# A decoder layer on eight cores: low parts of the later weights move from GpSimd to VectorE, their rounding to ScalarE

## The chip, the cores and the metric

The kernel runs on the eight cores of one Trainium2 chip. Each core computes 128 of the 1024 output rows from its own rotated copy of the input; the cores exchange nothing. The time of a run is that of the slowest core, in device microseconds (us). The engines are TensorE (PE in the rows; PEld is its weight load), VectorE (DVE), ScalarE (ACT), GpSimd (POOL) and SyncE (SP), which issues nearly all loads.

## The reference

One layer of a decoder trunk in float32, of width 1024, with 1024 tokens:

```python
h = rmsnorm(x, mix_norm_g)
dq, dk, dv, sq, sk, sv, gcols = jnp.split(h @ w_in, SPLIT_POINTS, axis=-1)
o_diff = diff_attention(dq, dk, dv, lam, ...)     # 8 heads, two 64-wide softmax maps per head
o_dil = dilated_mixer(sq, sk, sv)                 # 3 groups x 4 heads of 128
g_diff, g_dil = jnp.split(sigmoid(gcols + b_gate), 2, axis=-1)
x = x + (g_diff * (o_diff @ w_branch_diff) + g_dil * (o_dil @ w_branch_dil)) @ w_out
...                                               # cross-attention into 256 memory tokens
a, b = jnp.split(rmsnorm(x, ffn_norm_g) @ w_up, 2, axis=-1)
x = x + (gelu(causal_dwconv(a, conv_w, conv_b)) * b) @ w_down
return rmsnorm(x, final_norm_g)
```

In a differential head the two maps are softmaxes of the head's two query and key halves, and the output weighs the values by p0 - lam * p1.

## The kernel before

Weights come as tiles of 128 x 1024 numbers (512 KB) in one stream, into a ring of 5 buffers (`raw`) and, from the branch projections on, of 16 (`tail_raw`). The products that need the most precision for their time are made in three passes of rounded numbers: a weight tile is split into a high part `w_hi` (rounded to fp32r, a format that TensorE multiplies in fewer passes) and a low part `w_lo` (the tile less its high part), and hi x hi, hi x lo and lo x hi are added up. Other weights are multiplied as full float32 (`project_own`, `project_pair`).

24 tiles are split in this way (`SPLIT_TILES`): 4 key and 4 value tiles of the dilated branch (numbers 0 to 7), then for each pair of differential heads four: key of the even head, value of the even head, value of the odd head, key of the odd head (numbers 8 to 23). `w_hi` and `w_lo` have 4 places, so a tile can be rounded when TensorE is done with the tile four numbers before it. GpSimd's `split` rounds and subtracts in this order; only the roundings of tiles 0 and 1 are ScalarE's (`by_act`). TensorE waits for `ready(i)`, a count of subtracted tiles, and so does SP before it refills a ring buffer (`fill_ring`).

A differential head on TensorE is, in order: `project(("k", h, 0))`, the first half of the keys (24 matmuls of 512 columns); the queries; `project(("k", h, 1))` with the transposes of the head before between its matmuls; at even heads `diff_out(h - 1)`; `pair_values(0)`, half of the values (48 matmuls of 256 columns); the scores of the head and of its two halo rows; `pair_values(1)`. Then the next head begins with its key projection. VectorE's list for a head is written out by hand: `take_keys`, `turn_halo`, `q_lo`, `take_keys` for the second half, the bias of the next slope, `take_values(h, 0)`, the maxima over the scores, after ScalarE's exponentials the two maps' scaling and difference, `take_values(h, 1)`, and last the scaling of the halo rows `df_ph`. `take_values(h, i)` waits for the end of `pair_values(i)`. Each engine runs its list in order, so whatever stands in front of an instruction delays it.

The feed-forward part runs over 22 tiles `f`: TensorE projects the pair (a, b) of tile f, and three tiles later multiplies the gated result with the down projection's tile, again in three passes (`d_hi`, `d_lo`, `m_hi`, `m_lo`; 6 matmuls of 512 columns). ScalarE rounds `d_hi` two tiles ahead, GpSimd subtracts `d_lo`; VectorE takes the pair out of PSUM, convolves, forms the product `mm` and its low part `m_lo`. `d_hi` and `d_lo` have 4 places. SP refills a down tile's buffer when `d_ready` says that its low part is there.

Of the kernel before, what the change touches and what calls it, by code (L numbers as in the profile page):

```python
# [101 lines left out]
def diff_tile(kind, h):  # L102

    return W_DIFF + 6 * (h // 2) + {"k": (0, 4), "q": (1, 5), "v": (2, 3)}[kind][h % 2]
# [58 lines left out]

WARM = 5

BY_ACT = 2

TURN_BLOCK = 32
PARTS = P // TURN_BLOCK
# [115 lines left out]
def trunk_layer(nc, x, mem, w_stream, columns, ident, lambdas, final_gain, bias_diff, bias_diff_halo, bias_dil, bias_dil_halo, out):  # L285
# [4 lines left out]
    with ExitStack() as ctx:  # L290
# [3 lines left out]
        def sem(name):  # L294
            return ctx.enter_context(nc.semaphore(name))
# [42 lines left out]
        def view(at, n):  # L338
# [76 lines left out]
        const_in, cols_in, idn_in, const_ok, warm = sem("const_in"), sem("cols_in"), sem("idn_in"), sem("const_ok"), sem("warm")  # L415
        w_in = [sem(f"w_in{i}") for i in range(RAW)]
        tail_in = [sem(f"tail_in{i}") for i in range(TAIL_RAW)]
        w_rounded, w_rounded_act, w_ready = (
            sem(n) for n in ("w_rounded", "w_rounded_act", "w_ready"))
        k_rounded, k_ready, q_rounded = (sem(n) for n in ("k_rounded", "k_ready", "q_rounded"))  # L420
        wk_first, wk_in = sem("wk_first"), [sem(f"wk_in{i}") for i in range(2)]
        xt_full, xt_free = sem("xt_full"), sem("xt_free")
# [65 lines left out]
        def down_tile(f):  # L488
            return raw_tile(FF_TILE["down", f]).rearrange("p k e -> p (k e)")
# [15 lines left out]
        def loaded(n):  # L505

            if n < W_TAIL:
                return arrived(RING_AT["w", n])
            return tail_in[(n - W_TAIL) % TAIL_RAW], 16 * ((n - W_TAIL) // TAIL_RAW + 1)

        def by_act(i):

            return i < BY_ACT

        def rounded(i):

            if by_act(i):
                return w_rounded_act, i + 1
            return w_rounded, sum(not by_act(j) for j in range(i + 1))

        def ready(i):

            return w_ready, i + 1

        def by_part(queries):
# [156 lines left out]
        def _(pool):  # L682
# [76 lines left out]
            for k in range(1, NK):  # L759
                copy_own(k)  # L760
            root(x_rt, x_ms, 1, x_root)
            for i, n in enumerate(SPLIT_TILES):
                split(n)
                if i == SPLIT_NO[dil_tile("k", 0, DIL_H - 1)]:
                    clear_queries()
                    dil_tables()
# [3 lines left out]
            root(sub_rt, sub_ms, 1, sub_root)  # L770
            for i in range(2):
                root(st_rt[i], st_ms, i + 1, st_root)
            for f in range(FF_T):
                n = FF_TILE["down", f]
                pool.wait_ge(*loaded(n))
                pool.wait_ge(d_rounded, f + 1)
                pool.tensor_tensor(d_lo[:, f % DOWN_SPLIT, :], down_tile(f), d_hi[:, f % DOWN_SPLIT, :].bitcast(F32),  # L777
                                   ALU.subtract).then_inc(d_ready, 1)
            root(fin_rt, fin_stat, 1, fin_stat)


# [574 lines left out]
        def _(dve):  # L1356
# [267 lines left out]
            def turn_halo(h):  # L1624
# [5 lines left out]
                for i in range(PARTS):  # L1630
                    part = slice(i * TURN_BLOCK, (i + 1) * TURN_BLOCK)
                    dve.transpose(df_aT[part, :, OWN:], df_ph[part].rearrange("p (b q) -> p b q", b=NB)[:, :, part]).then_inc(df_turned, 1)

            for h in range(DIFF_H):
                def next_slope():

                    if h:
                        dve.wait_ge(diff_table, 2 * h)
                        dve.tensor_scalar(df_bias, df_bias, 0.5, None, ALU.mult).then_inc(diff_table, 1)
                        dve.tensor_scalar(df_bias_h, df_bias_h, 0.5, None, ALU.mult).then_inc(diff_table, 1)  # L1640
                        return
                    dve.wait_ge(diff_table_in, 32)
                    dve.tensor_scalar(df_bias.rearrange("p (r c i) -> p r c i", r=4, c=2), by_block(df_raw), 0.5, None,
                                      ALU.mult).then_inc(diff_table, 1)
                    dve.wait_ge(diff_table, 1)
                    dve.tensor_scalar(df_bias_h.rearrange("p (r c i) -> p r c i", r=4, c=2), by_block(df_raw_h), 0.5, None,
                                      ALU.mult).then_inc(diff_table, 1)

                take_keys([(("k", h, 0), slice(0, HALF), slice(0, HALF))])
                if h:  # L1650
                    turn_halo(h - 1)
                if h == 0:
                    for r in range(4):
                        take_weighed(r)
                key = ("q", h)
                dve.wait_ge(q_rounded, h + 1)
                for m in range(2):
                    rows, at = halo_place(m)
                    dve.scalar_tensor_tensor(by_part(qh_lo)[at], halo_of(key, rows), DIFF_SCALE, by_part(qh_hi)[at].bitcast(F32),
                                             ALU.mult, ALU.subtract)  # L1660
                dve.scalar_tensor_tensor(q_lo[:, :], pj(key, Q), DIFF_SCALE, q_hi[:, :].bitcast(F32), ALU.mult,
                                         ALU.subtract).then_inc(pj_free, 1)
                take_keys([(("k", h, 1), slice(HALF, S), slice(HALF, S))])
                next_slope()
                take_values(h, 0)
                dve.wait_ge(diff_table, 2 * h + 2)

                def halo_max(i):
                    key = ("h", h, i)
                    at = slice(i * HALF, (i + 1) * HALF)  # L1670
                    dve.wait_ge(pj_ready, FILL[key] + 1)
                    dve.tensor_tensor_reduce(df_ph[:, at], pj(key, HALF), df_bias_h[:, at], 1.0, -3e38, ALU.add, ALU.max,
                                             mxh[:, i:i + 1]).then_inc(pj_free, 1)

                halo_max(0)
                for m in range(2):
                    dve.wait_ge(df_s, 2 * h + m + 1)
                    dve.tensor_tensor_reduce(df_p[m], banks(SC + 2 * m, S), df_bias, 1.0, -3e38, ALU.add, ALU.max,
                                             mx[:, m:m + 1]).then_inc(df_max, 1)
                dve.wait_ge(df_max, 2 * h + 2)  # L1680
                dve.tensor_scalar(nm, mx, -1.0, None, ALU.mult).then_inc(df_neg, 1)  # L1681
                halo_max(1)
                dve.wait_ge(pj_free, FILL["h", h, 1] + 1)
                dve.tensor_reduce(mh, mxh[:, 0:2], AX_X, ALU.max).then_inc(df_hmax, 1)
                dve.wait_ge(df_hmax, h + 1)
                dve.tensor_scalar(nmh, mh, -1.0, None, ALU.mult).then_inc(df_neg, 1)

                dve.wait_ge(df_exp, 3 * h + 2)
                dve.reciprocal(rd, den).then_inc(df_rec, 1)
                dve.wait_ge(df_rec, 2 * h + 1)  # L1690
                dve.tensor_scalar(coef, rd[:, 1:2], neglam, None, ALU.mult).then_inc(df_coef, 1)
                dve.tensor_scalar(df_p[0], df_p[0], rd[:, 0:1], None, ALU.mult).then_inc(df_scaled, 1)
                dve.wait_ge(df_coef, h + 1)
                dve.wait_ge(df_scaled, h + 1)
                dve.scalar_tensor_tensor(df_a, df_p[1], coef, df_p[0], ALU.mult, ALU.add).then_inc(df_comb, 1)
                dve.wait_ge(df_exp, 3 * h + 3)
                dve.reciprocal(rdh, denh).then_inc(df_rec, 1)
                take_values(h, 1)
                dve.wait_ge(df_rec, 2 * h + 2)
                dve.tensor_scalar(df_ph, df_ph, rdh, sign, ALU.mult, ALU.mult).then_inc(df_halo, 1)  # L1700

            turn_halo(DIFF_H - 1)
            for j in range(2 * NK):
# [114 lines left out]
            def split_gated(f):  # L1818
                dve.wait_ge(m_rounded, f + 1)
                dve.tensor_tensor(m_lo[:, f % 3, :], mm[:, f % 3, :], m_hi[:, f % 3, :].bitcast(F32),  # L1820
                                  ALU.subtract).then_inc(m_ready, 1)

            for f in range(FF_T):
                take_two(("b", f), ab[:, f % 3], over(rstd[:, 1, :], 2), ALU.mult)
                if f:
                    gated(f - 1)
                dve.wait_ge(conv0, f + 1)
                for tap, done in ((1, conv1), (2, conv2)):
                    w_tap = col[:, C_CONVW + tap * FF_T + f:C_CONVW + tap * FF_T + f + 1]
                    dve.scalar_tensor_tensor(cv[:, f % 3, :], ab[:, f % 3, 0, tap:tap + OWN], w_tap, cv[:, f % 3, :],  # L1830
                                             ALU.mult, ALU.add).then_inc(done, 1)
                    if tap == 1:
                        dve.wait_ge(conv1, f + 1)
                if f:
                    split_gated(f - 1)
            gated(FF_T - 1)
            split_gated(FF_T - 1)

# [12 lines left out]
        def _(act):  # L1851
# [219 lines left out]
            for h in range(DIFF_H):  # L2071
                copies = diff_copies(h - 1) if h else []
                if h:
                    keys_over([] if h % 2 else [lambda: diff_out(h - 2)], [(("k", h, 0), slice(0, HALF))])
                key = ("q", h)
                act.wait_ge(pj_ready, FILL[key] + 1)
                for m in range(2):
# [15 lines left out]
                                   accum_out=den[:, m:m + 1]).then_inc(df_exp, 1)  # L2093
                act.wait_ge(df_neg, 2 * h + 2)
                act.activation(df_ph, df_ph, ACT.Exp, bias=nmh, accum_out=denh).then_inc(df_exp, 1)

            diff_out(DIFF_H - 2)
            for copy in diff_copies(DIFF_H - 1):
# [177 lines left out]
```

## Time and profile before

| | |
|---|---|
| median of 3 runs | 710.38 us (705.82 to 725.07) |
| profiled execution | 706.58 us; span of its slowest core, core 1, 703.8 us |
| spans of the 8 cores | 696.7 to 703.8 us |
| TensorE busy | 687.5 us (98%) |
| weight loads | 635.2 us (90%) |
| VectorE busy | 334.0 us (47%) |
| ScalarE busy | 199.3 us (28%) |
| GpSimd busy | 166.3 us (24%) |
| chain that ended last | TensorE 89%, DMA 5%, VectorE 2% |

The span is the time from the first to the last instruction of the core; the execution's own time is 2.8 us longer. Busy time of TensorE counts matmuls from their issue to their modelled end. The differential heads lie at about 235 to 466 us of the span, the gates and the branch and output projections behind them until 540, the cross-attention until 586, the feed-forward part until the end.

### The profile page before, as it was taken

How to read it: one execution, taken by the hardware profiler on the slowest of the kernel's cores; microseconds unless marked ns; L12 is line 12 of the kernel's file. 1: busy time of each engine (PE TensorE's matmuls, PEld its weight loads, DVE VectorE, ACT ScalarE, POOL GpSimd, SP SyncE). 2: the span in 40 equal slices, each digit the busy share in tenths (PEclk: the TensorE clock that was granted, in tenths of full speed). 3: DMA queues.
4: the chain of work that ended last, by engine and by line, in shares of the span. 5: the costliest groups of instructions: out<-in, count | busy, mean ns of one | idle time of the engine just before them, and what ended most of it. 6: DMA issues, size and time to landing. Idle time of an engine off the chain costs nothing.

```text
span 703.8 us, 12248 instructions; the slowest of 8 cores (696.7 to 703.8 us)
## 1 busy us (share of the span) xinstructions
PE 687.5 (98%) x5103; PEld 635.2 (90%) x5103; DVE 334.0 (47%) x735; ACT 199.3 (28%) x429; POOL 166.3 (24%) x111
## 2 busy tenths in 40 slices
PE   8999999999999999999999999999999899999996
PEld 4999989999889988888888888889999799999995
DVE  0874322337572364463556445361222313777775
ACT  3872123432410032221213212121103114433342
POOL 0312500617001500610440060001000004454542
PEclk9999999999999999999999999999999979999999
DMA  8995899407266611253031030117999948899960
GB/s 230 328 317 192 268 285 252 169 1 211 60 186 239 216 38 40 77 163 120 1 121 34 28 110 10 31 61 210 285 317 322 319 167 283 261 309 324 322 204 30
DMA packets 44709, 125.65 MB, mean 179 GB/s; under 512 B 4208, under 2 KB 15344, under 8 KB 44144
## 3 DMA queue, kind: packets, MB, share of 16 engines
q1 hardware_dynamic: 41856, 116.49, 53.1%
q10 hardware_dynamic: 2800, 8.39, 3.3%
q8 instruction: 40, 0.66, 0.4%
q14 instruction: 13, 0.11, 0.0%
HBM read 118.05 MB, written 6.82 MB: 177 GB/s over the span
## 4 chain that ended last, share of the span: by engine, by line
PE 89%; DMA 5%; DVE 2%; issue 1%; ACT 1%; POOL 0%; SPq 0%; DVEq 0%; POOLq 0%; ACTq 0%
PE ps L1246 18%; PE ps L824 9%; PE ps L917 4%; PE ps L916 4%; PE ps L918 4%; PE ps L806 4%; PE ps L808 4%; PE ps L807 4%; DMA raw<-w_stream 4%; PE ps L999 3%; PE ps L873 3%; PE ps L929 3%; PE ps L838 3%; PE ps L1078 2%; PE ps L1099 2%; PE ps L1190 2%
## 5 line engine op out<-in xcount | busy, mean ns | idle before, releaser
L1246 PEld LDWEIGHTS ps<-xg,tail_raw 128*128 128x128 f32 x832 | 96.3, 190 | 1.4
L1246 PE MATMUL ps<-xg,tail_raw 128*128 128x130 f32 x832 | 97.2, 275 | 0.0
L694 POOL TENSOR_SCALAR w_hi<-raw 128x1024 fp32r<-128x1024 f32 x22 | 25.7, 1168 | 205.6 <-PE ps L918 120.0
L916 PE MATMUL ps<-w_hi,h_hi 128*128 128x256 f32 x256 | 72.7, 284 | 0.0
L917 PE MATMUL ps<-w_lo,h_hi 128*128 128x256 f32 x256 | 72.4, 283 | 0.0
L918 PE MATMUL ps<-w_hi,h_lo 128*128 128x256 f32 x256 | 72.4, 283 | 0.0
L824 PE MATMUL ps<-h_own,raw 128*128 128x130 f32 x576 | 67.9, 275 | 0.3 <-DVE gates L1706 0.3
L824 PEld LDWEIGHTS ps<-h_own,raw 128*128 128x128 f32 x576 | 66.6, 190 | 1.0 <-issue 0.5
L777 POOL TENSOR_TENSOR d_lo<-tail_raw,d_hi 128x1024 fp32r<-128x1024 f32 x22 | 52.9, 2405 | 48.3 <-ACT d_hi L2154 48.3
L696 POOL TENSOR_TENSOR w_lo<-raw,w_hi 128x1024 fp32r<-128x1024 f32 x24 | 59.3, 2472 | 7.1 <-ACT w_hi L1871 5.1
L1816 DVE TENSOR_TENSOR mm<-cv,ab 128x128 f32<-128x128 f32 x22 | 48.5, 2204 | 25.4 <-ACT cv L2147 25.4
L806 PE MATMUL ps<-h_hi,w_hi 128*128 128x512 f32 x128 | 53.0, 414 | 0.0
L808 PE MATMUL ps<-h_hi,w_lo 128*128 128x512 f32 x128 | 50.3, 393 | 0.0
L807 PE MATMUL ps<-h_lo,w_hi 128*128 128x512 f32 x128 | 50.0, 391 | 0.0
L917 PEld LDWEIGHTS ps<-w_lo,h_hi 128*128 128x128 f32 x256 | 48.6, 190 | 0.5
L916 PEld LDWEIGHTS ps<-w_hi,h_hi 128*128 128x128 f32 x256 | 48.6, 190 | 0.5
L918 PEld LDWEIGHTS ps<-w_hi,h_lo 128*128 128x128 f32 x256 | 48.6, 190 | 0.0
L1360 DVE TENSOR_TENSOR k_rows<-ps,rstd_x 128x512 f32<-128x512 f32 x16 | 11.1, 692 | 73.4 <-PE ps L808 73.4
L2092 ACT ACTIVATE attn<-attn,small 128x1024 f32<-128x1024 f32 x16 | 18.3, 1145 | 81.6 <-DVE small L1681 81.6
L700 POOL TENSOR_TENSOR small<-small,neg_half 66x2 f32<-66x2 f32 (+4 forms) x6 | 7.7, 1278 | 141.0 <-DVE small L1364 134.0
L873 PE MATMUL ps<-mn_f,raw 128*128 128x256 f32 x128 | 29.0, 381 | 1.9 <-DMA raw<-w_stream 1.9
L929 PE MATMUL ps<-raw,mn_f 128*128 128x128 f32 x256 | 29.8, 276 | 0.6 <-DMA raw<-w_stream 0.6
(279 smaller groups left out, 1361.8 us busy)
## 6 DMA issues: line engine op xcount, KB each, us to landing
tail_raw<-w_stream SPq DMA_DIRECT2D x102, 512.0 KB, 7.6
raw<-w_stream SPq DMA_DIRECT2D x81, 512.0 KB, 6.4
x_by_token<-xt_st ACTq DMA_DIRECT2D x8, 512.0 KB, 8.5
raw<-x_by_token SPq DMA_DIRECT2D x8, 512.0 KB, 6.4
attn<-x SPq DMA_DIRECT2D x6, 512.0 KB, 14.6
wk<-w_stream SPq DMA_DIRECT2D x8, 256.0 KB, 6.7
wk<-w_stream SPq DMA_DIRECT2D x4, 512.0 KB, 12.3
raw<-w_stream SPq DMA_DIRECT2D x6, 256.0 KB, 11.0
```

The source lines that it names most:

```text
L696: pool.tensor_tensor(lo, raw_tile(n), hi.bitcast(F32), ALU.subtract).then_inc(w_ready, 1)
L777: pool.tensor_tensor(d_lo[:, f % DOWN_SPLIT, :], down_tile(f), d_hi[:, f % DOWN_SPLIT, :].bitcast(F32), ALU.subtract).then_inc(d_ready, 1)
L806: pe.matmul(out_ap, w_hi[:, place, k, :], hi[:, k, cols], start=(k == 0), stop=False)
L807: pe.matmul(out_ap, w_hi[:, place, k, :], lo[:, k, cols], start=False, stop=False)
L808: last = pe.matmul(out_ap, w_lo[:, place, k, :], hi[:, k, cols], start=False, stop=(k == NK - 1))
L824: last = pe.matmul(pj(key, Q), raw_tile(n)[:, k, :], h_own[:, k, :], start=(k == 0), stop=(k == NK - 1))
L873: last = pe.matmul(pj(key, MEM), raw_tile(W_MEM + n)[:, k, :], mn_f[:, k, :], start=(k == 0), stop=(k == NK - 1))
L916: pe.matmul(out_ap, hi[:, k, tokens], w_hi[:, place, k, :], start=(k == 0), stop=False)
L917: pe.matmul(out_ap, hi[:, k, tokens], w_lo[:, place, k, :], start=False, stop=False)
L918: last = pe.matmul(out_ap, lo[:, k, tokens], w_hi[:, place, k, :], start=False, stop=(k == NK - 1))
L929: last = pe.matmul(pj(key, 2 * P)[:, i * P:(i + 1) * P], mn_f[:, k, j * P:(j + 1) * P], raw_tile(n)[:, k, :], start=(k == 0 and i == 0), s ...
L1246: last = pe.matmul(ps[:, pair_bank(key), j * Q:(j + 1) * Q], raw_tile(n)[:, k, :], source[:, k, :], start=(k == 0), stop=(k == NK - 1))
```

## The change

The roundings of split tiles 12 to 23 (keys and values of heads 2 to 7) go from GpSimd to ScalarE, and their subtractions to VectorE; GpSimd keeps tiles 0 to 11. The 22 subtractions of the down projection go from GpSimd to VectorE too. Tiles 12 and up get a count of their own, `w_ready_dve`.

```diff
-BY_ACT = 2
+BY_ACT, BY_DVE = 2, 12
@@ by_act, rounded, ready
-            return i < BY_ACT
+            return i < BY_ACT or i >= BY_DVE
...
+            if i >= BY_DVE:
+                return w_ready_dve, i - BY_DVE + 1
             return w_ready, i + 1
@@ GpSimd
-            for i, n in enumerate(SPLIT_TILES):
+            for i, n in enumerate(SPLIT_TILES[:BY_DVE]):
                 split(n)
...
-            for f in range(FF_T):
-                n = FF_TILE["down", f]
-                pool.wait_ge(*loaded(n))
-                pool.wait_ge(d_rounded, f + 1)
-                pool.tensor_tensor(d_lo[:, f % DOWN_SPLIT, :], down_tile(f), d_hi[:, f % DOWN_SPLIT, :].bitcast(F32),
-                                   ALU.subtract).then_inc(d_ready, 1)
@@ VectorE
+            def low_weights(n):
+                i = SPLIT_NO[n]
+                dve.wait_ge(*rounded(i))
+                dve.tensor_tensor(w_lo[:, i % SPLIT], raw_tile(n), w_hi[:, i % SPLIT].bitcast(F32), ALU.subtract).then_inc(w_ready_dve, 1)
...
                 if h:
                     turn_halo(h - 1)
+                if h and h % 2 == 0:
+                    for i in range(2):
+                        low_weights(diff_tile("v", h + i))
...
                 dve.tensor_scalar(df_ph, df_ph, rdh, sign, ALU.mult, ALU.mult).then_inc(df_halo, 1)
+                if 0 < h < DIFF_H - 1:
+                    low_weights(diff_tile("k", h // 2 * 2 + (1 if h % 2 == 0 else 2)))
...
+            def low_down(f):
+                dve.wait_ge(d_rounded, f + 1)
+                dve.tensor_tensor(d_lo[:, f % DOWN_SPLIT, :], down_tile(f), d_hi[:, f % DOWN_SPLIT, :].bitcast(F32),
+                                  ALU.subtract).then_inc(d_ready, 1)
...
                 if f:
                     split_gated(f - 1)
+                low_down(f)
             gated(FF_T - 1)
@@ ScalarE
+                if h and h % 2 == 0:
+                    for i in range(2):
+                        round_weights(SPLIT_NO[diff_tile("v", h + i)])
                 key = ("q", h)
...
                 act.activation(df_ph, df_ph, ACT.Exp, bias=nmh, accum_out=denh).then_inc(df_exp, 1)
+                if 0 < h < DIFF_H - 1:
+                    round_weights(SPLIT_NO[diff_tile("k", h // 2 * 2 + (1 if h % 2 == 0 else 2))])
```

VectorE at the end of head 1 and the start of head 2, before. Each row is a line of the program, the operation, what it writes and reads, its shape and, in brackets, the semaphores that it waits for: `pj_ready` counts finished products of TensorE, `df_exp` ScalarE's exponentials. The row with `attn<-ps,small 128x512` is `take_values(1, 1)`, the one behind it the scaling of `df_ph`; `k_rows` and `k_lo` are the next head's keys.

```order
L1692 TENSOR_SCALAR attn<-attn,small 128x1024
L1695 SCALAR_TENSOR_TENSOR attn<-attn,small 128x1024 [waits df_scaled,df_coef]
L1697 RECIPROCAL small<-small 128x1 [waits df_exp]
L1620 TENSOR_TENSOR attn<-ps,small 128x512 [waits pj_ready]
L1700 TENSOR_SCALAR attn<-attn,small 128x1024 [waits df_rec]
L1360 TENSOR_TENSOR k_rows<-ps,rstd_x 128x512 [waits pj_ready]
```

The same place in the changed kernel:

```order
L1696 TENSOR_SCALAR attn<-attn,small 128x1024
L1699 SCALAR_TENSOR_TENSOR attn<-attn,small 128x1024 [waits df_scaled,df_coef]
L1701 RECIPROCAL small<-small 128x1 [waits df_exp]
L1616 TENSOR_TENSOR attn<-ps,small 128x512 [waits pj_ready]
L1704 TENSOR_SCALAR attn<-attn,small 128x1024 [waits df_rec]
L1633 TENSOR_TENSOR w_lo<-raw,w_hi 128x1024 [waits w_rounded_act]
L1356 TENSOR_TENSOR k_rows<-ps,rstd_x 128x512 [waits pj_ready]
```

The low part `w_lo` of head 2's key tile is now the last instruction of head 1, behind `take_values` and the scaling, and in front of the keys of head 2.

VectorE in the feed-forward part, the last tiles of the changed kernel (`ab` is the pair taken from PSUM, `cv` the convolution; before, the rows with `d_lo` were GpSimd's and the others stood in the same order):

```order
L1731 TENSOR_TENSOR ab<-ps,rstd 128x260 [waits pj_ready]
L1822 TENSOR_TENSOR mm<-cv,ab 128x128 [waits m_ready,gelu_ok]
L1841 SCALAR_TENSOR_TENSOR cv<-ab,col,cv 128x128 [waits conv0]
L1841 SCALAR_TENSOR_TENSOR cv<-ab,col,cv 128x128 [waits conv1]
L1826 TENSOR_TENSOR m_lo<-mm,m_hi 128x128 [waits m_rounded]
L1831 TENSOR_TENSOR d_lo<-tail_raw,d_hi 128x1024 [waits d_rounded]
L1822 TENSOR_TENSOR mm<-cv,ab 128x128 [waits m_ready,gelu_ok]
L1826 TENSOR_TENSOR m_lo<-mm,m_hi 128x128 [waits m_rounded]
L1853 TENSOR_SCALAR small<-small 128x1 [waits fin_sq]
```

The low part of a down tile closes VectorE's work for each tile, and that of the last one stands in front of the last product `mm`.

## Rows read from the trace of the kernel before

**Rows 1.** Busy time in two stretches, core 1: from, to, length, engines, PEclk, DMA, GB/s.
```profile
244.00:460.00 216.00, 216.00 (x1419) 189.09 (x1419) 110.21 (x228) 48.26 (x103) 44.11 (x24) 1.00 0.20 65
590.00:694.00 104.00, 104.00 (x808) 99.02 (x808) 73.42 (x107) 41.54 (x85) 53.53 (x23) 1.00 0.82 264
```
**Rows 2.** Who waited for whom, TensorE, whole span: total, times, longest; the longest entry.
```profile
PE ps L838 <- DVE pxh L1793: 2.0, 1, 2.0
```
**Rows 3.** Timeline from head 1 to head 2: start, length, engine, instruction.
```profile
281.88 0.18 ACT L2095 ACTIVATION_READ_ACCUMULATOR attn<-attn,small 128x1 f32 x1
...
282.27 0.28 PE L918 MATMUL ps<-w_hi,h_lo 128*128 128x256 f32 x1
282.38 0.40 PE L806 MATMUL ps<-h_hi,w_hi 128*128 128x512 f32 x1
...
283.43 0.67 DVE L1620 TENSOR_TENSOR attn<-ps,small 128x512 f32<-128x512 f32 x1
...
284.02 0.87 DVE L1700 TENSOR_SCALAR attn<-attn,small 128x1024 f32<-128x1024 f32 x1
```
**Rows 4.** Timeline from head 2 to head 3.
```profile
314.84 0.40 PE L806 MATMUL ps<-h_hi,w_hi 128*128 128x512 f32 x1
...
316.48 0.80 DVE L1700 TENSOR_SCALAR attn<-attn,small 128x1024 f32<-128x1024 f32 x1
```
**Rows 5.** Low parts of the keys, one line's instructions in the heads: min/median/max ns.
```profile
L1370 DVE TENSOR_TENSOR k_lo<-k_rows,k_hi x14: 691/693/2810, 260.7 to 452.6; 128x512 fp32r<-128x512 f32 x14
```
**Rows 6.** Groups of instructions, ScalarE, 585 to 704 us: busy us, mean ns.
```profile
L2154 ACT ACTIVATE d_hi<-tail_raw 128x1024 fp32r<-128x1024 f32 x22 | 23.1, 1054 | 15.7 <-DMA tail_raw<-w_stream 10.7 <-PE ps L1347 4.9
```
**Rows 7.** Timeline of the first part of head 2.
```profile
290.67 0.64 ACT L1862 ACTIVATE k_hi<-k_rows 128x512 fp32r<-128x512 f32 x1 [3.15 <-DVE k_rows L1360]
...
292.07 1.83 DVE L1632 STREAM_TRANSPOSE attn<-attn 32x256 f32<-32x256 f32 x4
...
294.29 0.29 DVE L1661 SCALAR_TENSOR_TENSOR q_lo<-ps,q_hi 128x130 fp32r<-128x130 f32 x1
...
297.96 1.97 PE L1099 MATMUL ps<-attn 128*128 128x132 f32 x16
...
299.55 2.81 DVE L1370 TENSOR_TENSOR k_lo<-k_rows,k_hi 128x512 fp32r<-128x512 f32 x1 [0.70 <-ACT k_hi L1862]
```
**Rows 8.** Timeline of a feed-forward tile, and of the end of that part.
```profile
683.29 3.74 PE L1246 MATMUL ps<-xg,tail_raw 128*128 128x130 f32 x32
...
684.74 2.38 POOL L777 TENSOR_TENSOR d_lo<-tail_raw,d_hi 128x1024 fp32r<-128x1024 f32 x1 [2.54 <-ACT d_hi L2154]
684.83 2.44 DVE L1816 TENSOR_TENSOR mm<-cv,ab 128x128 f32<-128x128 f32 x1 [1.29 <-ACT cv L2147]
...
688.24 3.74 PE L1246 MATMUL ps<-xg,tail_raw 128*128 128x130 f32 x32
...
694.67 0.28 DVE L1820 TENSOR_TENSOR m_lo<-mm,m_hi 128x128 fp32r<-128x128 f32 x1
...
695.10 0.47 PE L1345 MATMUL ps<-d_hi,m_hi 128*128 128x512 f32 x1 [0.22 <-DVE m_lo L1820]
```
**Rows 9.** Busy time, core 1, behind the first waits of the cross-attention.
```profile
561.00:572.00 11.00, 9.63 (x46) 8.99 (x45) 2.94 (x8) 2.29 (x7) 0.00 (x0) 0.53 0.63 223
```
**Rows 10.** The same on core 3.
```profile
560.00:564.00 4.00, 3.55 (x18) 3.55 (x19) 1.29 (x3) 1.31 (x5) 0.00 (x0) 0.57 0.96 329
```
**Rows 11.** The same on core 5.
```profile
560.00:566.00 6.00, 4.63 (x37) 4.15 (x38) 2.37 (x7) 2.29 (x7) 0.00 (x0) 1.00 0.97 287
```
**Rows 12.** Core 7 at the end of the program.
```profile
691.00:692.00 1.00, 0.10 (x1) 0.00 (x0) 0.14 (x1) 0.82 (x4) 0.00 (x0) 1.00 0.00 0
693.00:694.00 1.00, 0.00 (x0) 0.00 (x0) 1.00 (x2) 0.00 (x0) 0.00 (x0) 0.75 0.00 0
```
**Rows 13.** Core 6 at the end of the program.
```profile
696.00:697.00 1.00, 0.50 (x3) 0.08 (x1) 0.00 (x0) 1.00 (x3) 0.00 (x0) 1.00 0.00 0
700.00:701.00 1.00, 0.00 (x0) 0.00 (x0) 0.00 (x0) 0.00 (x0) 0.00 (x0) 0.83 1.03 389
```

More of the change, by code:

```diff
@@ L417, in trunk_layer @@
         tail_in = [sem(f"tail_in{i}") for i in range(TAIL_RAW)]
-        w_rounded, w_rounded_act, w_ready = (
-            sem(n) for n in ("w_rounded", "w_rounded_act", "w_ready"))
+        w_rounded, w_rounded_act, w_ready, w_ready_dve = (
+            sem(n) for n in ("w_rounded", "w_rounded_act", "w_ready", "w_ready_dve"))
         k_rounded, k_ready, q_rounded = (sem(n) for n in ("k_rounded", "k_ready", "q_rounded"))
@@ L511, in by_act @@
         def by_act(i):
-            return i < BY_ACT
+            return i < BY_ACT or i >= BY_DVE
         def rounded(i):
             if by_act(i):
-                return w_rounded_act, i + 1
+                return w_rounded_act, sum(by_act(j) for j in range(i + 1))
             return w_rounded, sum(not by_act(j) for j in range(i + 1))
         def ready(i):
+            if i >= BY_DVE:
+                return w_ready_dve, i - BY_DVE + 1
             return w_ready, i + 1
```

## Prediction

> **What bounds the kernel now.** I read the two stages that the change touches as stretches first. Over 216 us of the differential heads TensorE is busy for all 216.00 us, and over 104 us of the feed-forward stage for all 104.00 us [rows 1]. The list of TensorE's waits holds nothing in the heads at all; its longest entry in the whole span is a 2.0 us wait in the cross-attention [rows 2]. VectorE in the same stretches is busy 110 of 216 and 73 of 104 us, ScalarE 48 and 42, GpSimd 44 and 54 [rows 1]. So TensorE sets the pace; the work that the change takes from GpSimd hides behind it today, and the question is only whether it still does in its new place.
>
> The second reading is the timeline at the end of a head. TensorE's last matmul of `pair_values(1)` starts at 282.27, and at 282.38 it begins the key projection of the next head without a gap [rows 3]. That start needs the weights of the next key tile, both parts. GpSimd had them ready long before. VectorE at that moment is behind TensorE: it starts `take_values(h, 1)` at 283.43 and the scaling of `df_ph` at 284.02 [rows 3]. That costs nothing now, since nothing that TensorE needs soon stands behind these two. At the end of the next head it is the same: TensorE goes on at 314.84, the scaling starts at 316.48 [rows 4].
>
> **The change, part by part.**
>
> *Low parts of the later key tiles (six of them, heads 2 to 7).* They now stand on VectorE behind the scaling of `df_ph`, as its last instruction of heads 1 to 6, and TensorE's next key projection waits for each. The order makes it a closed chain: end of `pair_values(1)`, then `take_values(h, 1)`, which waits for that end, then the scaling, then the low part, then TensorE. The pause, step by step at the first boundary: the scaling starts at 284.02 and takes 0.80 us where GpSimd is quiet [rows 3, 4]; VectorE's successive instructions overlap by some 0.07 us (the instruction at 283.43 lasts 0.67 and the next starts 0.59 later [rows 3]), so the low part starts near 284.75. Its length is not in the trace. The same subtraction takes 0.28 us at 128 columns [rows 8] and 0.69 at 512 [rows 5]; the slope of 0.41 per 384 columns gives 0.69 + 0.55 = 1.24 us at 1024. Bounds: 0.80, a one-input instruction of 1024 columns [rows 4], and 1.38, twice the 512. I take 1.24, since two rows of the same operation point to it. It ends at 285.99; from the end of a VectorE result to the matmul that waited for it are 0.15 us (694.67 + 0.28 to 695.10 [rows 8]). TensorE starts at 286.14 instead of 282.38: 3.76 us. At the second boundary: 316.48 + 0.73 + 1.24 + 0.15 = 318.60 against 314.84, again 3.76. With the bounds of the length a pause is 3.3 to 3.9. I take 3.8, and **six of them are 22.8 us** (19.9 to 23.5). Nothing absorbs them, for TensorE has no idle time in the heads to give back [rows 1].
>
> *High parts of these tiles by ScalarE.* One takes 1.05 us (the same rounding in the feed-forward stage [rows 6]). At the end of a head ScalarE's last exponential is read out by 282.06 [rows 3]; the rounding ends near 283.2, before VectorE reaches the low part at 284.75. It is covered by VectorE's own lateness and adds nothing. If that lateness went, it would still be shorter than `take_values` plus the scaling.
>
> *Value tiles, two at the start of heads 2, 4 and 6.* ScalarE rounds both after `k_hi` (290.67 + 0.64, so until 293.4) and VectorE subtracts after its transposes, from 293.9 on: until 296.4. Behind them wait `q_hi` and the copies of the difference on ScalarE and `q_lo` on VectorE, which slides from 294.29 to about 296.4 [rows 7]. TensorE needs the value tiles and the bank that `q_lo` frees after `diff_out(h-1)`, which starts at 297.96 and lasts 1.8 to 2 us [rows 7], so near 299.8. Cover: 3 us. Cost 0; were the cover gone, it would be whatever VectorE lacks, some 2.5 us three times. In exchange `k_lo` at 299.55, which was held for 2.81 us beside GpSimd, falls back to 0.69 [rows 5, 7]. Nobody waits for it either.
>
> *SP's queue.* A ring slot is now free when VectorE has subtracted. For the key tiles this is about a head later, and the loads queued behind it are those of the head after next. I cost it at 0; the transfer queue is far from full in the heads (DMA share 0.20 [rows 1]).
>
> *Low parts of the down projection, 22 tiles.* GpSimd's 2.38 us at 684.74 go. Beside them VectorE's product `mm` takes 2.44 us where a subtraction of the same shape takes 0.28 [rows 8]: it is held until GpSimd is done. It should shrink to about 0.28 in all 22 tiles. VectorE gains 22 x 2.1 = 46 us and gets 22 x 1.24 = 27 us, which leaves it at about 55 of 104 us [rows 1]. TensorE sees neither: a tile takes it 4.95 us (683.29 to 688.24 [rows 8]), all busy. Only at the end, where no more projections cover the last tiles, does it wait 0.2 us for `m_lo` [rows 8]. There the held product goes and two low parts enter the chain; by the same sums the last `m_lo` comes about 0.3 us later. I take 0, between -0.2 and +0.5.
>
> The Trainium skill, "Perfetto Trace Analysis", section "Identifying the Most-Contended Engine", speaks against my reading of full stretches: matmul busy time is not a good measure for TensorE, and the busy time of weight loads should be used instead. By that, 5.0 us of the feed-forward stage (99.02 of 104 [rows 1]) could be hidden waits that this change might win back, and the sum would be 5 us lower.
>
> **The clock.** A pause of 3.8 us is longer than any that TensorE has now. After the waits in the cross-attention the granted clock fell to half speed, the 1.2 GHz level: on core 3 for 3.4 us (mean 0.57 over 4 us [rows 10]), on core 1 for about 10.3 of 11 us [rows 9], while on core 5 it stayed at 1.00 [rows 11]. At the end of the program one sees how soon it falls once matmuls stop: on core 7 they end at 691.10 and it falls in 693 to 694, 2.4 us later [rows 12]; on core 6, the latest of the eight, 4.2 us later [rows 13]. Seven of eight are within 3.8 us. So I expect a fall in most of the six pauses. Of a low stretch of 3.4 us up to 1.4 lie in the pause itself; 2.0 to 3.4 us of matmuls run at half rate and cost 1.0 to 1.7 us. Allowing for pauses where it holds I take 1.2, **six times 7.2 us** (0 to 10.2).
>
> The Trainium skill, "TensorE: Matmul & The Clock Gate", section "HAM oscillation", describes this loop: waits between bursts of matmuls let the gate close again, so every burst starts cold. By it all six pauses would pay, 706.6 + 22.8 + 10.2 = 739.6; by core 5's row none would, 729.4.
>
> **Sum.** 706.6 (the profiled execution; its span is 703.8) + 22.8 + 7.2 = **737 us**. The median of the runs shown is 710.4, 3.8 above that execution.
>
> **Rivals.**
> - *The pauses come, the clock holds.* For it: core 5 [rows 11]. Against it: the falls at the end of the program [rows 12, 13]. 706.6 + 22.8 = 729.4. Chance 0.24.
> - *Every pause brings a long low stretch as on core 1* [rows 9]: half of 10.3 us is 5.2 us each, 706.6 + 22.8 + 6 x 5.2 = 760. Against it: cores 3 and 5. Chance 0.09.
> - *The other side: the hold was what TensorE ran on.* VectorE's product is held for 2.1 us in each of 22 tiles, in a loop that runs TensorE, ScalarE, VectorE and back. If the matmuls only look busy and the loop sets the 4.95 us, up to 46 us come back: 706.6 + 30 - 46 = 691. It decides from 30 us on, 1.4 us per tile. For it: GpSimd and VectorE run into each other in every tile [rows 8]. Against it: TensorE's list of waits has nothing there but 0.2 us at the end, and weight loads are busy for 95% [rows 1]; no more than 5 us can be hiding. Chance 0.03.
> - *The change does not delay the key tiles* (VectorE reaches the low part while TensorE is still in `pair_values(1)`), so that less than 14 us are lost: about 712. Against it: `take_values(h, 1)` in front of it waits for the end of exactly that work. Chance 0.04.
>
> My forecast keeps 0.60.
>
> **Numbers.** The range runs from 706.6 + 19.9 = 727 (short pauses, the clock holds) to 748: 706.6 + 23.5 + 10.2 = 740, 3.8 for a median above the profiled execution, and some long low stretches on the slowest core. What a measurement here can tell from no change is about 2%, 14 us. Faster by more than that: part of the third rival, 0.02. Within: the rest of it and the last rival, 0.05. Slower: 0.93.
>
> **What would show it.** In the profile after: TensorE idle six times for about 3.8 us before the first matmul of `project(("k", h, 0))`, released by VectorE's `w_lo`; no such wait ahead of the value tiles; VectorE's `w_lo` and `d_lo` at about 1.24 us; `mm` at 0.28; the feed-forward stage still at 4.95 us per tile; a granted clock below 1 after most pauses. The prediction is wrong if TensorE goes from `pair_values(1)` to the next key projection without a gap, or if the tile time of the feed-forward stage changes.

## The result, and the profile after

| | before | changed |
|---|---|---|
| profiled execution | 706.58 us | 736.28 us |
| span of its slowest core | 703.8 us | 733.7 us |
| spans of the 8 cores | 696.7 to 703.8 | 730.3 to 733.7 |
| mean granted clock by core | 0.991 to 0.998 | 0.980 to 0.984 |
| median of 4 runs | 717.62 us | 748.02 us |
| TensorE busy | 687.5 us (98%) | 696.9 us (95%) |

The change made the kernel slower: the ratio to the kernel before is 1.042, with an interval from 1.036 to 1.049. The four runs of the changed kernel took 736.28, 737.50, 758.55 and 759.16 us, those of the kernel before 705.82, 710.38, 724.87 and 725.07. In many executions some cores ran at a lower granted clock, whatever the kernel, so the ratio leaves such executions out, the medians in the table don't, and the experiments below are compared by the typical span: the median span of those cores whose mean clock is within 0.015 of the best that the kernel showed. The typical span of the kernel before is 700.1 us (134 cores of the 29 executions that ran beside the experiments), that of the changed one 732.8 us (26 cores of 4): 32.7 us more. A whole execution goes by its slowest core; the shorter ones lie 3 to 8 us above the typical span, so the two are not set against each other below. The forecast of 737 us met the two shorter runs, 736.28 and 737.50; the median of all four, 748.02, lies just above the range's top of 748.

Who waited for whom, TensorE, slowest core of the changed kernel (total, times, longest):

```profile
PE ps L802 <- DVE w_lo L1633: 20.8, 6, 3.5
PE ps L834 <- DVE pxh L1799: 2.0, 1, 2.0
```

The longest entry before, 2.0 us in the cross-attention [rows 2], is now the second. Above it stands a wait that did not exist: six times, up to 3.5 us each, for VectorE's low part of a key tile. This entry is the same on all eight cores, 20.8 us in six.

Timeline of the changed kernel from head 1 to head 2, to be read against [rows 3]:

```profile
281.72 1.04 ACT L1883 ACTIVATE w_hi<-raw 128x1024 fp32r<-128x1024 f32 x1
...
282.01 0.28 PE L914 MATMUL ps<-w_hi,h_lo 128*128 128x256 f32 x1
283.18 0.67 DVE L1616 TENSOR_TENSOR attn<-ps,small 128x512 f32<-128x512 f32 x1
283.77 0.81 DVE L1704 TENSOR_SCALAR attn<-attn,small 128x1024 f32<-128x1024 f32 x1
284.49 1.22 DVE L1633 TENSOR_TENSOR w_lo<-raw,w_hi 128x1024 fp32r<-128x1024 f32 x1
285.76 0.80 PE L802 MATMUL ps<-h_hi,w_hi 128*128 128x512 f32 x1 [3.47 <-DVE w_lo L1633]
286.36 0.63 PE L803 MATMUL ps<-h_lo,w_hi 128*128 128x512 f32 x1
```

ScalarE has rounded the tile by 282.76. VectorE takes the values at 283.18, scales at 283.77 and subtracts at 284.49, in that order; TensorE goes on at 285.76. Without the wait its next matmul would have followed the one at 282.01 after 0.12 us, at 282.13: the pause is 3.63 us. The last row shows the second cost: a matmul of 512 columns takes 0.63 us here where it takes 0.40 at full clock [rows 3].

The clock around two pauses, core 0 of the changed kernel (from, to, length, the engines' busy time, PEclk, DMA share, GB/s):

```profile
284.00:289.00 5.00, 5.00 (x21) 4.12 (x20) 0.00 (x0) 0.00 (x0) 0.00 (x0) 0.66 0.32 105
289.00:294.00 5.00, 5.00 (x35) 4.49 (x34) 0.69 (x1) 0.78 (x3) 0.00 (x0) 1.00 0.01 3
318.00:322.00 4.00, 0.65 (x3) 0.56 (x4) 3.30 (x5) 0.35 (x1) 0.00 (x0) 1.00 0.00 0
322.00:326.00 4.00, 4.00 (x12) 3.17 (x11) 0.00 (x0) 0.00 (x0) 0.00 (x0) 0.57 0.77 262
```

In the pause itself (318 to 322, TensorE busy for 0.65 of 4 us) the clock still stands at 1.00. In the stretch right behind it, in which TensorE is busy throughout, the mean is 0.57: 3.4 us at the lower level, 1.2 GHz. A mean of 0.66 over the 5 us from 284 on is again 3.4 us. By 289 the clock is back at 1.00. On the eight cores of this execution 47 of the 48 pauses have such a fall. It begins between 1.5 us after TensorE goes on (core 3) and 0.5 us before (core 6), and lasts 3.4 us; only the first on core 2 begins earlier, 1.4 us before, and lasts 6.8 us. The one pause without a fall is the first on core 6. These two stretches, core 2 first:

```profile
284.00:292.00 8.00, 6.24 (x20) 5.08 (x21) 1.71 (x2) 0.00 (x0) 0.00 (x0) 0.57 0.24 66
283.00:291.00 8.00, 4.53 (x27) 3.81 (x26) 3.83 (x6) 1.00 (x2) 0.00 (x0) 1.00 0.22 66
```

In a low stretch one matmul of 512 columns follows the other after 0.43 us (286.36 is followed by 286.78 and 287.21), at full clock after 0.23, so some 46% of its time is lost. By that estimate the low stretches behind the six pauses cost 7.3 us on core 6, 10.4 on core 2 and 9.2 on the mean of the eight cores.

The value tiles, VectorE, head 2 of the changed kernel:

```profile
299.74 2.36 DVE L1633 TENSOR_TENSOR w_lo<-raw,w_hi 128x1024 fp32r<-128x1024 f32 x2
...
305.47 0.69 DVE L1366 TENSOR_TENSOR k_lo<-k_rows,k_hi 128x512 fp32r<-128x512 f32 x1 [0.69 <-ACT k_hi L1874]
...
311.63 0.69 DVE L1616 TENSOR_TENSOR attn<-ps,small 128x512 f32<-128x512 f32 x1 [4.26 <-PE ps L914]
```

They are hidden: VectorE waits 4.26 us for TensorE before `take_values(2, 0)`, 2.1 us more than in the kernel before, since `k_lo` is no longer held (0.69 us where it was 2.81 [rows 7]).

The feed-forward part of the changed kernel, groups of instructions from 612 to 733 us (busy us, mean ns, idle time ahead and its cause), and two tiles of TensorE's timeline:

```profile
L1831 DVE TENSOR_TENSOR d_lo<-tail_raw,d_hi 128x1024 fp32r<-128x1024 f32 x22 | 26.8, 1219 | 0.0
...
L1822 DVE TENSOR_TENSOR mm<-cv,ab 128x128 f32<-128x128 f32 x22 | 6.4, 291 | 38.8 <-ACT cv L2164 38.8
```

```profile
703.29 3.74 PE L1242 MATMUL ps<-xg,tail_raw 128*128 128x130 f32 x32
708.24 3.74 PE L1242 MATMUL ps<-xg,tail_raw 128*128 128x130 f32 x32
```

The product `mm` fell from 2.44 [rows 8] to 0.29 us, and a tile still takes TensorE 4.95 us. The 42 us by which `mm` shrank (from 48.5 to 6.4 us in all) went to VectorE's new work, `d_lo` with 26.8 us, and to idle time: VectorE waits 38.8 us for ScalarE ahead of `mm`, and ScalarE in turn waits for transfers. Its longest waits in the same stretch:

```profile
ACT d_hi L2171 <- DMA tail_raw<-w_stream: 44.7, 14, 4.2
```

### The profile page after: what moved, and what is told of

It is laid out like the page before. It is cut to its first block, busy times and chain, and to the rows that moved or that the text cites. A ratio compares the mean times of both kernels' runs of the same rounds, so it can differ in the third digit from the quotient of the medians.

```text
span 733.7 us, 12226 instructions; the slowest of 8 cores (730.3 to 733.7 us)
## 1 busy us (share of the span) xinstructions
PE 696.9 (95%) x5103; PEld 640.6 (87%) x5103; DVE 325.7 (44%) x769; ACT 209.4 (29%) x441; POOL 68.9 (9%) x65
## 4 chain that ended last, share of the span: by engine, by line
PE 69%; issue 15%; DVE 9%; DMA 3%; ACT 3%; SPq 0%; DVEq 0%; POOL 0%; POOLq 0%
PE ps L820 9%; PE ps L1242 7%; PE ps L802 5%; PE ps L803 4%; PE ps L804 4%; DMA raw<-w_stream 3%; PE ps L995 3%; PE ps L869 3%; PE ps L925 3%; PE ps L1057 3%; PE ps L913 3%; PE ps L912 3%; PE ps L914 3%; PE ps L834 3%; PE ps L1074 2%
## 5 line engine op out<-in xcount | busy, mean ns | idle before, releaser
L802 PE MATMUL ps<-h_hi,w_hi 128*128 128x512 f32 x128 | 57.8, 452 | 20.8 <-DVE w_lo L1633 20.8
L803 PE MATMUL ps<-h_lo,w_hi 128*128 128x512 f32 x128 | 54.3, 424 | 0.0
L804 PE MATMUL ps<-h_hi,w_lo 128*128 128x512 f32 x128 | 54.2, 423 | 0.0
L802 PEld LDWEIGHTS ps<-h_hi,w_hi 128*128 128x128 f32 x128 | 26.3, 205 | 26.6 <-DVE w_lo L1633 22.0
L2171 ACT ACTIVATE d_hi<-tail_raw 128x1024 fp32r<-128x1024 f32 x22 | 23.1, 1054 | 54.1 <-DMA tail_raw<-w_stream 44.7
L1874 ACT ACTIVATE k_hi<-k_rows 128x512 fp32r<-128x512 f32 x16 | 10.1, 630 | 81.6 <-DVE k_rows L1356 81.6
L804 PEld LDWEIGHTS ps<-h_hi,w_lo 128*128 128x128 f32 x128 | 26.6, 208 | 6.5
L803 PEld LDWEIGHTS ps<-h_lo,w_hi 128*128 128x128 f32 x128 | 26.6, 207 | 4.6
```

Source lines behind the costliest of these rows:

```text
L802: pe.matmul(out_ap, w_hi[:, place, k, :], hi[:, k, cols], start=(k == 0), stop=False)
L803: pe.matmul(out_ap, w_hi[:, place, k, :], lo[:, k, cols], start=False, stop=False)
L804: last = pe.matmul(out_ap, w_lo[:, place, k, :], hi[:, k, cols], start=False, stop=(k == NK - 1))
L2171: act.activation(d_hi[:, f % DOWN_SPLIT, :], down_tile(f), ACT.Copy).then_inc(d_rounded, 1)
```

## The experiments

| kernel | executions, cores | typical span, us | against before |
|---|---|---|---|
| before | 29, 134 | 700.1 | |
| changed | 4, 26 | 732.8 | +32.7 |
| keys_on_gpsimd | 5, 30 | 700.5 | +0.4 |
| keys_early | 5, 30 | 700.8 | +0.7 |
| keys_sooner | 4, 22 | 718.6 | +18.5 |
| warm_pause | 4, 24 | 723.8 | +23.7 |
| keys_twice | 2, 16 | 742.0 | +41.9 |
| keys_only | 6, 30 | 740.7 | +40.6 |
| before_warm_cross | 7, 32 | 698.3 | -1.8 |
| early_warm_cross, two jobs | 8, 24 and 8, 22 | 697.8 and 698.0 | -2.3 and -2.1 |

**1. The key tiles back on GpSimd.**

```diff
-BY_ACT, BY_DVE = 2, 12
+BY_ACT, BY_DVE = 2, [13, 14, 17, 18, 21, 22]     # the value tiles alone; membership instead of i >= BY_DVE
...
-                if 0 < h < DIFF_H - 1:
-                    low_weights(diff_tile("k", ...))     # and round_weights on ScalarE
```

> The changed kernel with the six later key tiles given back to GpSimd, rounding and subtraction; value tiles and down projection stay on ScalarE and VectorE. Theory (the whole loss is the key tiles' low parts at the end of six heads): no wait of TensorE for low weights in the heads, and the time of the kernel before, about 706 us (ratio 1.00). Rival (the value tiles' or the down projection's move costs or wins time of its own): the time lies away from 706 by that amount, above 710 if the value tiles hold TensorE up, below 700 if VectorE's freed product comes back to TensorE.

Measured: 706.44 and 705.60 us in the two shortest executions, 707.88 in the shortest of the kernel before beside them; typical span 700.5. No wait for low weights stands in TensorE's list. So the whole loss hangs on the six key tiles, and while these stay on GpSimd the rest of the change (6 value tiles, 22 tiles of the down projection) makes no difference that can be seen (0.4 us).

**2. The same engines, another place.**

```diff
                 next_slope()
+                if 0 < h < DIFF_H - 1:
+                    low_weights(diff_tile("k", ...))
                 take_values(h, 0)
...
                 dve.tensor_scalar(df_ph, df_ph, rdh, sign, ALU.mult, ALU.mult).then_inc(df_halo, 1)
-                if 0 < h < DIFF_H - 1:
-                    low_weights(diff_tile("k", ...))
```

(and ScalarE's rounding from behind the exponentials to ahead of its wait for the maxima).

> The changed kernel with everything on the same engines, but the key tile of the next head rounded by ScalarE behind the second key half and subtracted by VectorE in front of take_values(h, 0), some 25 us sooner. Theory (the place in VectorE's list costs the time, not the engine): no pauses, about 706 us (ratio 1.00); VectorE's wait before take_values(h, 0) shrinks from 2.5 us at odd heads to about 1.2, from 4.3 to about 3 at even ones. Rival (VectorE has too much to do in a head, wherever it stands): take_values(h, 0) and the maxima slide, the chain behind them ends later, and 710 to 720 remain.

Measured: 705.51 us in the shortest execution, typical span 700.8; no wait for `w_lo` stands in TensorE's list. VectorE in heads 2 and 3, core 2:

```profile
303.59 1.22 DVE L1633 TENSOR_TENSOR w_lo<-raw,w_hi 128x1024 fp32r<-128x1024 f32 x1
307.93 0.69 DVE L1616 TENSOR_TENSOR attn<-ps,small 128x512 f32<-128x512 f32 x1 [3.12 <-PE ps L914]
...
334.17 1.22 DVE L1633 TENSOR_TENSOR w_lo<-raw,w_hi 128x1024 fp32r<-128x1024 f32 x1
336.72 0.69 DVE L1616 TENSOR_TENSOR attn<-ps,small 128x512 f32<-128x512 f32 x1 [1.33 <-PE ps L914]
```

The same 1.22 us stand now in front of a wait for TensorE, which is still 3.12 us long at the even head and 1.33 at the odd one, as expected. VectorE and ScalarE can carry the work; its place at the end of the list cost the time.

**3. One step sooner.**

```diff
                 dve.reciprocal(rdh, denh).then_inc(df_rec, 1)
+                if 0 < h < DIFF_H - 1:
+                    low_weights(diff_tile("k", ...))
                 take_values(h, 1)
```

> The changed kernel with the key tile's low part moved in front of take_values(h, 1) and the scaling of the halo rows, one step sooner. Theory on the pause: it shrinks by those two, 1.3 us, from 3.6 to about 2.3 us, six times 7.8 us less. For the clock two views: if it falls after a pause of 2.3 us as after 3.6, the time is 736.3 - 7.8 = 728.5; if it holds then, another 10 us go and it is about 718. Rival (the length of the pause is not set by what stands in front): 736.

Measured: typical span 718.6 us (22 cores of four executions, which took 740.92 to 758.99 us). Waits of TensorE on core 0, and the clock behind the first pause, around the second and around the fourth:

```profile
PE ps L802 <- DVE w_lo L1633: 12.8, 6, 2.1
```

```profile
286.00:291.00 5.00, 5.00 (x18) 4.07 (x19) 1.15 (x2) 0.00 (x0) 0.00 (x0) 0.66 0.34 105
316.00:324.00 8.00, 5.86 (x42) 5.38 (x41) 5.88 (x13) 4.46 (x7) 0.00 (x0) 1.00 0.11 13
388.00:394.00 6.00, 5.72 (x18) 4.55 (x19) 1.55 (x3) 0.00 (x0) 0.00 (x0) 0.72 0.25 87
```

The waits fell by 8.0 us, from 20.8 to 12.8, as the two instructions in front are worth. The span fell by 14.2, so 6 us more than the waits. The clock tells where from: on the four cores of the profiled execution whose spans enter the typical span (0, 1, 4 and 5) it fell behind two or three of the six pauses, 9 of 24, and held behind the others (1.00 from 316 to 324). The result lies between the two views on record, as the clock does: 7.8 us less if it falls behind every pause, some 18 us less if it holds. The 718 of the second view is the time of an execution, and that the typical span has the same figure is chance. What decides behind which pauses it falls stays open.

**4. The pause filled with work that nobody needs.**

```diff
                     steps = diff_steps(h - 1)
+                    if h >= 2:
+                        pe.wait_ge(df_max, 2 * h)
+                        for _ in range(14):
+                            pe.matmul(bank(SC), h_hi[:, 0, 0:P], h_hi[:, 0, 0:HALF], start=True, stop=True)
                     project(("k", h, 0), ...)
```

> The changed kernel with 14 extra matmuls of 512 columns (3.2 us at full clock) whose result nobody reads, in front of the key projection of heads 2 to 7, where TensorE pauses. The work that the output needs still starts when the low part is ready. Theory (the pause itself costs 3.6 us, and a fall of the clock behind it another 1.7 us each): the clock holds at 1.00 through the heads, the pauses stay, 736.3 - 10 = 726 us. Rival (the clock falls are not the pauses' doing, or they cost nothing): 736 and clock falls as before; with extra matmuls that last into the key projection, more.

Measured: 727.12 us in the shortest execution, typical span 723.8. Core 0, the first pause and the heads as a whole:

```profile
282.36 3.40 PE L1150 MATMUL ps<-h_hi 128*128 128x512 f32 x14
284.72 1.22 DVE L1638 TENSOR_TENSOR w_lo<-raw,w_hi 128x1024 fp32r<-128x1024 f32 x1
...
285.99 0.50 PE L803 MATMUL ps<-h_hi,w_hi 128*128 128x512 f32 x1 [0.23 <-DVE w_lo L1638]
```

```profile
244.00:485.00 241.00, 239.64 (x1524) 207.01 (x1523) 121.63 (x245) 59.33 (x116) 0.00 (x0) 1.00 0.18 59
```

The key projection starts as late as in the changed kernel, 3.63 us after the extra matmuls begin, and the clock is 1.00 over all heads. The pauses alone are thus worth 23.7 us (723.8 less 700.1), and the falls of the clock behind them 9.0 us (732.8 less 723.8), 1.5 us each. The heads by themselves say the same. From the first key projection of head 1 to the last of head 7, core 0, in the kernel before, in this one and in the changed one:

```profile
L806 PE MATMUL ps<-h_hi,w_hi x112: 389/397/477, 252.1 to 448.9; 128*128 128x512 f32 x112
L803 PE MATMUL ps<-h_hi,w_hi x112: 389/397/504, 253.6 to 472.7; 128*128 128x512 f32 x112
L802 PE MATMUL ps<-h_hi,w_hi x112: 387/397/632, 251.2 to 479.7; 128*128 128x512 f32 x112
```

That is 196.8, 219.1 and 228.5 us: 22.3 us for the six pauses and 9.4 for the clock.

**5. A longer pause.**

```diff
                 if 0 < h < DIFF_H - 1:
+                    dve.tensor_tensor(w_lo[...], raw_tile(n), w_hi[...].bitcast(F32), ALU.subtract).then_inc(x_acc, 1)
+                    dve.wait_ge(x_acc, NK + h)
                     low_weights(n)
```

> The changed kernel with the subtraction of each later key tile made twice in a row, the second in place of the only one. Theory: the pause grows by 1.2 us, from 3.6 to 4.8, six times 7.2 us; if each low stretch of the clock still costs 1.7 us the time is 736.3 + 7.2 = 743.5. Other view on the clock (it falls a fixed time after the last matmul, so a longer pause takes more of the low stretch into itself): about 0.6 us less per pause, 740. Rival (the pause isn't VectorE's list): 736.

Measured: 747.72 and 745.63 us, typical span 742.0. The six waits sum to 28.3 us on the slowest core, 7.5 more than before the doubling, but the typical span grew by 9.2. Core 0, around the second pause:

```profile
326.00:334.00 8.00, 6.12 (x15) 4.83 (x16) 1.79 (x2) 0.00 (x0) 0.00 (x0) 0.57 0.36 131
```

A mean of 0.57 over 8 us is 6.9 us at the lower level, twice the 3.4 us seen behind a pause of 3.6 us. The clock fell 0.9 us before TensorE went on and then stayed low for twice as long. On each of the eight cores three or four of the six pauses are so, 28 of 48; the others have 3.4 us. Both views on record missed: a longer pause does not take the low stretch into itself and cost less of it (740 us), and a low stretch doesn't always cost the same (743.5 us, 7.2 more, where 9.2 more were measured).

**6. Only the key tiles moved.**

```diff
-BY_ACT, BY_DVE = 2, 12
+BY_ACT, BY_DVE = 2, [12, 15, 16, 19, 20, 23]     # value tiles and the down projection stay on GpSimd
```

> Only the six later key tiles on ScalarE and VectorE; the value tiles and the down projection stay on GpSimd, as before the change. Theory: six pauses with their clock falls, 736 us at least. At the ends of heads 1, 3 and 5 GpSimd begins on the value tiles at the same moment and its subtraction (2.4 us) holds VectorE's: if that happens the pauses there are about 2.5 us longer, 744 in all. Rival (no hold): six pauses alike, 736. Rival on the whole loss (the down projection's move had a part in it): below 733.

Measured: 745.86 and 745.33 us in the two shortest executions, typical span 740.7, so 8 us more than the whole change. VectorE and GpSimd on core 7, two pauses and the GpSimd work beside the first:

```profile
281.84 3.35 DVE L1640 TENSOR_TENSOR w_lo<-raw,w_hi 128x1024 fp32r<-128x1024 f32 x1
322.54 1.22 DVE L1640 TENSOR_TENSOR w_lo<-raw,w_hi 128x1024 fp32r<-128x1024 f32 x1
```

```profile
279.74 1.64 POOL L696 TENSOR_SCALAR w_hi<-raw 128x1024 fp32r<-128x1024 f32 x1 [41.35 <-PE ps L921]
281.46 2.65 POOL L698 TENSOR_TENSOR w_lo<-raw,w_hi 128x1024 fp32r<-128x1024 f32 x1
```

At the end of head 1 VectorE's subtraction begins while GpSimd subtracts a value tile and lasts 3.35 us, at the end of head 2, with GpSimd idle, 1.22. The hold costs 2.1 us at each of three pauses: TensorE's six waits on core 7 sum to 27.4 us instead of 20.8. The low stretch of the clock at these three is 6.8 us instead of 3.4, as behind the long pauses of experiment 5. Within the whole change the move of the value tiles thus did help: it kept GpSimd out of the way.

**7 and 8. The clock in the cross-attention.**

```diff
             cross_scores(1)
+            fill(4)      # matmuls of 256 columns, float32, into the bank of ("xo", 0) before its use
             pe.wait_ge(xh_prob, 1)
...
                 turn(("xp", g), ...)
+                if g == 0:
+                    fill(1)
```

> The kernel before with five extra matmuls of 256 columns in float32 (0.43 us each) whose result nobody reads, four in front of the first transposes of the cross-attention's probabilities (where TensorE waits 2.0 us), one behind the transposes of the first two heads (0.7 us). Theory: the clock holds at 1.00 there on the six cores on which it fell, which gives back half of a low stretch of 3.4 us (1.7 us), on the core with 10 us of it 5 us: 702 to 705 instead of 706.6. Rival (the fall isn't the waits' doing, or the fillers delay the transposes): 706 to 708.

> The changed kernel with the key tiles rounded and subtracted early, as in keys_early, and the five extra matmuls in the cross-attention. Theory: no pauses in the heads and no fall of the clock behind the cross-attention's waits: 702 to 705 us, the kernel before less 2 to 4 us. Rival: the extra matmuls give nothing, 705 to 707 as keys_early.

> The same kernel as early_warm_cross once more, since no execution of it stayed undisturbed on all cores. Theory: an execution in which the clock holds on all cores takes 701 to 703 us, the kernel before beside it 703 to 707. Rival (nothing gained over the early key tiles alone): 705 to 707.

Measured: the kernel before with the fill, 702.49 us in its shortest execution (703.3 in that of the kernel before beside it); typical span 698.3. Early key tiles with the fill: typical spans 697.8 and 698.0; the shortest of 16 executions took 723.49 us, so the 701 to 705 us that were expected of a whole execution were not seen. Core 1 of the kernel before with the fill, and of the kernel before:

```profile
550.00:585.00 35.00, 33.70 (x276) 31.04 (x274) 11.24 (x25) 9.78 (x27) 0.00 (x0) 1.00 0.77 256
```

```profile
550.00:585.00 35.00, 31.60 (x231) 29.34 (x230) 8.87 (x23) 6.84 (x22) 0.00 (x0) 0.85 0.73 233
```

The clock does hold, on all eight cores of the kernel before with the fill where it had fallen on six, so the waits were what let it fall, and a typical core gains 2 us, 0.3%. The execution's own time as a whole was not shown to fall: one execution of 702.49 stands against 703.3 to 707.9 of the kernel before.

## Why the prediction was right or wrong

- **TensorE sets the pace and hides the rest**: right. Nothing that was not in TensorE's way changed the time (experiment 1).
- **Six pauses of 3.8 us, 22.8 in all**: right in place, number and size. 3.63 us each in the trace, 21.8 in all; 22.3 within the heads and 23.7 by the typical span in experiment 4. The low part took 1.22 us where 1.24 was worked out from two shorter forms. That its place in VectorE's list makes the pause, and not the engine, is shown by experiment 2.
- **ScalarE's rounding and the value tiles cost nothing**: right (the tile was rounded by 282.76; 4.26 us of wait were left ahead of `take_values`).
- **The down projection's move costs nothing and gives nothing**: right, 4.95 us per tile before and after; the feared 0.3 us at the end did not show either, TensorE's one wait there is 0.2 us as before.
- **The clock, 7.2 us**: the mechanism right, the size low. Experiment 4 gives 9.0 us (9.4 within the heads), nearer to the 10.2 of the upper bound. What I had wrong is where the fall lies and how often it stays away. I let it begin up to 1.4 us inside the pause, and allowed for pauses where the clock holds. It fell at 47 of 48, and in 46 of these at most 0.5 us before TensorE went on, so nearly all of the 3.4 us were paid. The Trainium skill, "TensorE: Matmul & The Clock Gate", section "HAM oscillation", has a burst of matmuls start cold behind each long wait. This case agrees for pauses of 3.6 us (a fall at 47 of 48), except that a burst can run at full clock for up to 1.5 us before the fall. Behind the pauses of 2.3 us in experiment 3 the clock fell in 9 of 24.
- **The sum**: 736.6 against 736.28 in the profiled execution, but that it met so closely is partly luck. By the typical spans 32.7 us were lost where 30.0 had been forecast. The slowest core of the kernel before lay 3.7 us above its typical span (703.8 against 700.1; it is the core with the longest low stretch in the cross-attention [rows 9]), the slowest of the changed kernel only 0.9 above (733.7 against 732.8), and this made up for it.
- **The range**: the step that failed is the last term of its top, "3.8 for a median above the profiled execution". That term was the distance seen in three runs of the kernel before, and the distance measured is 11.7 us (748.02 against 736.28), since two of the four runs lie near 737 and two near 759. The change has no part in it that any run shows: with a fourth run the kernel before itself has 11.0 us (717.62 against 706.58). None of the rivals came true; of the long low stretches that the range also allowed for, the changed kernel's trace has one (6.8 us, core 2).
- **The rival on the other side**, that the held product was what TensorE ran on, is refuted: the hold is gone and the tile time is the same to 0.01 us. The 5 us that the share of weight loads left open did not come back either.

## What to carry to other kernels

When work moves to an engine with idle time, ask first what stands in front of it in that engine's list and who waits behind it: 1.22 us of work cost 5.5 us each time because they stood behind an instruction that waits for TensorE's last product and in front of TensorE's next one, and nothing at all 25 us earlier in the same list. Count the clock into a pause of the bound engine: here 3.6 us of idle brought 1.5 us more behind it. A hold between two engines that the trace shows in every tile (2 us in each of 22) is worth nothing while TensorE waits for neither of them. And when a forecast is of a median over few runs, look at how far apart the runs lie before adding a term for it.

## What the runs showed of the hardware

- In the changed kernel's trace TensorE's clock fell at 47 of 48 pauses of 3.6 us, for 3.4 us (once 6.8), beginning 1.5 us after to 0.5 us before TensorE went on (once 1.4 before). It fell behind 9 of 24 pauses of 2.3 us, and with pauses of 4.9 us the low stretch was twice as long (6.8 us) at 28 of 48.
- Matmuls whose result nobody reads keep the clock at 1.00 through such a pause, and give 9.0 us of 732.8 back.
- VectorE's subtraction of 1024 columns takes 1.22 us alone and 3.35 us when GpSimd's subtraction is under way; GpSimd's own takes 2.65 us then, and 2.37 us when VectorE is idle (its next one in experiment 6).
